# Last group of experts by output column, and layer-norm scale and shift from PSUM, in a transformer block with 32 experts

## The edit

For the last group only, a down load holds one block of 512 output columns with all 512 hidden rows of two experts, in place of a quarter of the rows with all columns. A partition receives it in pieces of 2 KB. TensorE transposes the hidden values in contiguous quarters to fit, works column block by column block, and runs `back` of a block after the matmuls of the next one. The last group stands outside the loop on every engine. After the experts TensorE writes the layer norm's gain (four banks) and the last two blocks of its bias (two banks) into PSUM, by matmuls of a row of ones with one row of `ln_gb`. VectorE reads them there. GpSimd adds the bias to chunks 0, 1, 4, 5, VectorE to 2, 3, 6, 7.

```diff
+    w_down_last = w_down[0].rearrange("(i v u) (j p) d -> i v p u j d", v=2, u=2, p=P)[QUADS - 1]
...
-        BIAS_POOL, BIAS_DVE = ((0, 3, 4, 1, 2, 5), (0, 1, 3, 4, 6)), ((6, 7), (2, 5, 7))
+        BIAS_POOL, BIAS_DVE = ((0, 3, 4, 1, 2, 5), (0, 1, 4, 5)), ((6, 7), (2, 3, 6, 7))
...
+        def spread_gain(c):
+            return bank[4 + c][:, :]
+
+        def spread_bias(c):
+            return bank[c - 2][:, :]
...
@@ SyncE
-            pairs(1, 0)
+            groups(1, QUADS - 1, 0)
+            for g in range(UNITS):
+                sp.wait_ge(duo_used, UNITS * (QUADS - 1) + (g - PLACES + 1 + (g == UNITS - 1)))
+                place, arrived, _ = later_place(0, g)
+                if g < GATE_UP:
+                    load_duo(QUADS - 1, g, place, arrived)
+                else:
+                    c, v = divmod(g - GATE_UP, 2)
+                    sp.dma_start(place.rearrange("p u (j n) -> p u j n", j=FT),
+                                 w_down_last[v][:, :, :, 512 * c:512 * c + 512]).then_inc(arrived, 16)
...
@@ ScalarE
                 for c in (0, 2, 3):
-                        if c == 3:
-                            act.wait_ge(duo_used, UNITS * i + UNITS)
+                    if last or c == 3:
+                        act.wait_ge(duo_used, UNITS * i + (GATE_UP + 2 * c + 2))
...
@@ VectorE
+                if last:
+                    dve.wait_ge(duo_used, UNITS * i + (GATE_UP + 4))
+                else:
                     dve.wait_ge(down_mm, 3 * i + 2)
...
-            dve.wait_ge(ln_in, 64)
             for n in range(TA * 4):
-                gain2(n)
+                dve.wait_ge(spread, n % 4 + 1)
+                ln_gain(dve, 1, y, n, spread_gain, gained_dve)
                 if n in BIAS_DVE[1]:
-                    ln_bias(dve, 1, y, n, out_dve)
+                    dve.wait_ge(spread, n % 4 + 3)
+                    dve.wait_ge(gained_dve[1], n + 1)
+                    dve.tensor_tensor(chunk(y, n), chunk(y, n), spread_bias(n % 4), ALU.add).then_inc(out_dve[1], 1)
...
@@ TensorE
-                    last = pe.transpose(bank[0][:, P * j:P * j + P], hid[:, j:DE:FT], ident)
+                    last = pe.transpose(bank[0][:, P * j:P * j + P],
+                                        hid[:, P * j:P * j + P] if by_columns else hid[:, j:DE:FT], ident)
...
+                for c in range(4 if by_columns else 0):
+                    w = [duo(GATE_UP + 2 * c), duo(GATE_UP + 2 * c + 1)]
+                    for j in range(FT):
+                        for u in range(QUAD):
+                            to, cols = quarter(bank[4 + c], u)
+                            last = mm(to, hid_t[:, j, cols], w[u // 2][:, u % 2, 512 * j:512 * j + 512],
+                                      start=(j == 0), stop=(j == FT - 1))
...
+                    if c > 0:
+                        back(c - 1)
...
-                for c in range(4):
+                for c in range(3 if by_columns else 0, 4):
                     back(c)
...
-            experts(0, 1)
-            overflow_rounds(pe, most, lambda r: experts(r, 0))
+            experts(0, 1, QUADS - 1)
+            quad_of_experts(QUADS - 1, 0, lambda g: later_place(QUADS - 1, g), True)
+            overflow_rounds(pe, most, lambda r: experts(r, 0, QUADS))
+
+            pe.wait_ge(ln_in, 64)
+            for c in range(4):
+                mm(spread_gain(c), ones[0:1, :], ln_gb[0:1, 0, 512 * c:512 * c + 512],
+                   start=True, stop=True).then_inc(spread, 1)
+            pe.wait_ge(ln_step, 4)
+            for c in (2, 3):
+                mm(spread_bias(c), ones[0:1, :], ln_gb[0:1, 1, 512 * c:512 * c + 512],
+                   start=True, stop=True).then_inc(spread, 1)
```

More of the change, by code:

```diff
@@ L295, in hybrid_block @@
         back_mm, y_added, y_stats = sem("back_mm"), sem("y_added"), sem("y_stats")
+        spread = sem("spread")
         GAIN_POOL, GAIN_DVE = ((0, 3, 4), ()), ((1, 2, 5, 6, 7), (0, 1, 2, 3, 4, 5, 6, 7))
-        BIAS_POOL, BIAS_DVE = ((0, 3, 4, 1, 2, 5), (0, 1, 3, 4, 6)), ((6, 7), (2, 5, 7))
+        BIAS_POOL, BIAS_DVE = ((0, 3, 4, 1, 2, 5), (0, 1, 4, 5)), ((6, 7), (2, 3, 6, 7))
         def chunk(buf, n):
@@ L447, in _, with groups @@
                 early_duo(g)
-            def pairs(first, before):
-                with sp.Fori(first, QUADS) as group:
+            def groups(first, end, before):
+                with sp.Fori(first, end) as group:
                     for g in range(UNITS):
@@ L456, in pairs @@
                         load_duo(group, g, place, arrived)
-            pairs(1, 0)
+            groups(1, QUADS - 1, 0)
[8 more added lines that the diff above has]
+                                 w_down_last[v][:, :, :, 512 * c:512 * c + 512]).then_inc(arrived, 16)
             def more(r):
-                pairs(0, r * (UNITS * QUADS))
+                groups(0, QUADS, r * (UNITS * QUADS))
             overflow_rounds(sp, most, more)
@@ L703, in _ @@
             act.activation(e_exp, e_off, ACT.Exp).then_inc(route_exp, 1)
[L705 to L721, removed]
-                        if c == 3:
-                            act.wait_ge(duo_used, UNITS * i + UNITS)
-                        else:
-                            act.wait_ge(down_mm, 3 * i + (c + 1))
-                        copy(y_slots[:, 512 * c:512 * c + 512], bank[4 + c][:, :]).then_inc(slots_act, 1)
@@ new lines, in quad_of_experts @@
+            def quad_of_experts(i, last):
+                for b in (0, 2):
+                    act.wait_ge(gather_mm, 4 * i + b + 1)
+                    copy(xg[:, 4 * b:4 * b + 4, :].rearrange("p k s -> p (k s)"), bank[4 + b][:, :]).then_inc(xg_act, 1)
+                act.wait_ge(gt_mm, i + 1)
+                copy(gated_t[:, :, :].rearrange("p a t -> p (a t)"), bank[1][:, 0:T]).then_inc(gt_ready, 1)
+                act.activation(scratch[:, :], cst[:, C_ONE:C_ONE + 1], ACT.Silu).then_inc(silu_table, 1)
+                act.wait_ge(silu_table, i + 1)
+                act.wait_ge(duo_used, UNITS * i + GATE_UP)
+                act.activation(silu, bank[2][:, :], ACT.Silu).then_inc(silu_ready, 1)
+                act.wait_ge(hidt_mm, i + 1)
+                copy(hid_t[:, :, :].rearrange("p j s -> p (j s)"), bank[0][:, :]).then_inc(hidt_ready, 1)
+                for c in (0, 2, 3):
+                    if last or c == 3:
+                        act.wait_ge(duo_used, UNITS * i + (GATE_UP + 2 * c + 2))
+                    else:
+                        act.wait_ge(down_mm, 3 * i + (c + 1))
+                    copy(y_slots[:, 512 * c:512 * c + 512], bank[4 + c][:, :]).then_inc(slots_act, 1)
@@ L728, in _, with experts @@
+            def experts(base, n):
+                with act.Fori(0, n) as p:
+                    quad_of_experts(base + p, False)
             most = fullest(act)
-            experts(0)
-            overflow_rounds(act, most, lambda r: experts(QUADS * r))
+            experts(0, QUADS - 1)
+            quad_of_experts(QUADS - 1, True)
+            overflow_rounds(act, most, lambda r: experts(QUADS * r, QUADS))
             act.wait_ge(ln_stat, 2)
@@ L1016, in _ @@
                 dve.sem_inc(ahead, AHEAD)
[L1018 to L1031, removed]
-                    dve.wait_ge(down_mm, 3 * i + 2)
[L1033 to L1047, removed]
@@ new lines, in quad_of_experts @@
+            def quad_of_experts(p, base, slots, extra_hots, last):
+                i = base + p
+                for b in (1, 3):
+                    dve.wait_ge(gather_mm, 4 * i + b + 1)
+                    dve.tensor_copy(xg[:, 4 * b:4 * b + 4, :].rearrange("p k s -> p (k s)"),
+                                    bank[4 + b][:, :]).then_inc(xg_dve, 1)
+                dve.wait_ge(silu_ready, i + 1)
+                dve.tensor_tensor(hid, silu, bank[3][:, :], ALU.mult).then_inc(hid_ready, 1)
+                one_hots(p + 1, slots)
+                dve.wait_ge(onehot_ready, i + extra_hots)
+                gated_hots(p + 1)
+                if last:
+                    dve.wait_ge(duo_used, UNITS * i + (GATE_UP + 4))
+                else:
+                    dve.wait_ge(down_mm, 3 * i + 2)
+                dve.tensor_copy(y_slots[:, 512:1024], bank[5][:, :]).then_inc(slots_dve, 1)
+                dve.wait_ge(y_init, TA * 4)
+                dve.wait_ge(y_stats, 8 * i + AHEAD)
+                for n in range(9):
+                    if n < 8:
+                        c, a = divmod(n, TA)
+                        part = y[:, a, 512 * c:512 * c + 512]
+                        dve.wait_ge(back_mm, 8 * i + n + 1)
+                        dve.tensor_tensor(part, part, bank[n % 4][:, :], ALU.add).then_inc(y_added, 1)
+                    if n > 0:
+                        c, a = divmod(n - 1, TA)
+                        dve.wait_ge(y_added, 8 * i + (n + AHEAD))
+                        dve.bn_stats(stats[:, a, c, :], y[:, a, 512 * c:512 * c + 512]).then_inc(y_stats, 1)
@@ L1049, in _, with experts @@
```

(46 more changed lines are left out.)

## The program it belongs to

```python
hid = jax.nn.silu(jnp.einsum('td,edf->tef', xt, w_gate)) * jnp.einsum('td,edf->tef', xt, w_up)
hid = hid * gates[:, :, None].astype(hid.dtype)
y = jnp.einsum('tef,efd->td', hid, w_down)          # w_down: (32, 512, 2048)
...
y = (xf - mu) * lax.rsqrt(var + NORM_EPS) * g.astype(jnp.float32) + b.astype(jnp.float32)   # _layernorm
...
h = _layernorm(DEEPNORM_ALPHA * h + moe, ln2_g[l], ln2_b[l])
```

## Baseline

| what | value |
|---|---|
| time, median of 3 | 1424.94 us (1424.17 to 1426.01) |
| profiled execution: its time | 1425.23 us |
| profiled execution: span of the trace | 1423.5 us |
| TensorE matmul busy | 73% |
| VectorE busy | 28% |
| ScalarE busy | 19% |
| GpSimd busy | 18% |
| bytes moved, mean rate over the span | 467.07 MB, 328 GB/s |
| rate in most slices from 500 us on | 421 to 423 GB/s |
| last down load issued / its matmuls begin | 1364.03 us / 1388.49 us |

### One profiled run, no edit

One profiled execution on the slowest core, in us unless ns is written; L12 is line 12 of the kernel. 1 busy time (PEld: TensorE's weight loads), 2 busy tenths in 40 slices (PEclk: granted clock), 3 DMA queues, 4 the chain that ended last, 5 costly groups with the idle time before them and its releaser, 6 DMA issues.

```text
span 1423.5 us, 15745 instructions
## 1 busy us (share of the span) xinstructions
PE 1033.5 (73%) x6508; PEld 614.8 (43%) x6508; DVE 403.0 (28%) x587; ACT 277.0 (19%) x426; POOL 253.0 (18%) x105
## 2 busy tenths in 40 slices
PE   7789888888997867865865865685596586668553
PEld 6678877777785513411421431241142143124211
DVE  5565666566645202000300300200030030011006
ACT  4254554545533100000100100000010010000002
POOL 3555554554733120000000000000000000000002
PEclk8899998999998888978978988898897888879876
DMA  9453444524956799999999999999999999999992
GB/s 287 101 139 88 115 118 119 146 93 152 365 186 282 282 421 421 421 421 421 422 422 422 422 422 422 422 422 422 422 422 422 422 422 423 422 422 422 422 422 107
DMA packets 133875, 467.07 MB, mean 328 GB/s; under 512 B 5072, under 2 KB 72656, under 8 KB 84176
## 3 DMA queue, kind: packets, MB, share of 16 engines
q1 hardware_dynamic: 132976, 466.51, 83.4%
q10 hardware_dynamic: 864, 0.06, 0.0%
HBM read 464.45 MB, written 2.10 MB: 328 GB/s over the span
## 4 chain that ended last, share of the span: by engine, by line
DMA 48%; PE 34%; DVE 11%; issue 4%; SPq 2%; ACT 1%; DVEq 0%; ACTq 0%; POOL 0%
DMA attention<-in_w_exp_down 16%; DMA ring<-in_w_exp_down 14%; DMA ring<-in_w_exp_up 13%; PE bank L1328 6%; PE bank L1373 6%; DMA attention<-in_w_exp_gate 4%; PE bank L1313 3%; PE bank L1117 3%; DVE attention L842 3%; PE bank L1118 2%; PE bank L1119 2%; DVE small L801 2%; PE bank L1146 2%; PE bank L1148 2%; PE bank L1147 2%
## 5 line engine op out<-in xcount | busy, mean ns | idle before, releaser
L1328 PE MATMUL bank<-ring,ot_arena 128*32 128x512 f32 x1536 | 236.5, 772 | 148.7 <-DMA ring<-in_w_exp_up 120.4
L1373 PE MATMUL bank<-ring,xt_arena 128*32 128x512 f32 x768 | 130.8, 843 | 110.5 <-DMA ring<-in_w_exp_down 110.5
L1328 PEld LDWEIGHTS bank<-ring,ot_arena 128*32 128x32 f32 x1536 | 61.6, 137 | 313.9 <-issue 313.8
L486 POOL TENSOR_TENSOR ring_r<-ring,ring_r 128x2048 fp32r<-128x2048 f32 x36 | 166.6, 4641 | 69.3 <-ACT ring_r L552 69.3
L528 POOL TENSOR_TENSOR small<-small,cst 128x2 f32<-128x2 f32 x2 | 1.4, 714 | 924.6 <-DVE small L902 924.6
L1117 PE MATMUL bank<-hx_r,ring_r 128*128 128x256 f32 x512 | 152.8, 298 | 7.9 <-issue 7.9
L1118 PE MATMUL bank<-ln_gb_r,ring_r 128*128 128x256 f32 x512 | 148.9, 291 | 0.0
L1119 PE MATMUL bank<-hx_r,ring_r 128*128 128x256 f32 x512 | 148.4, 290 | 0.0
L1373 PEld LDWEIGHTS bank<-ring,xt_arena 128*32 128x32 f32 x768 | 36.2, 146 | 204.9 <-issue 204.9
L1313 PEld LDWEIGHTS bank<-ot_arena,hx 128*128 128x128 f32 x512 | 114.1, 311 | 19.6 <-issue 18.7
L1313 PE MATMUL bank<-ot_arena,hx 128*128 128x128 f32 x512 | 116.6, 386 | 2.7 <-DVE hx L330 2.7
(11 more groups left out here) (195 smaller groups left out, 1315.3 us busy)
## 6 DMA issues: line engine op xcount, KB each, us to landing
ring<-in_w_exp_up SPq DMA_DIRECT2D x62, 2048.0 KB, 29.3
ring<-in_w_exp_down SPq DMA_DIRECT2D x48, 2048.0 KB, 29.5
ring<-in_w_exp_gate SPq DMA_DIRECT2D x34, 2048.0 KB, 30.5
ring<-in_w_in SPq DMA_DIRECT2D x32, 1024.0 KB, 9.0
attention<-in_w_exp_gate SPq DMA_DIRECT2D x15, 2048.0 KB, 26.1
ln_gb<-in_w_exp_gate SPq DMA_DIRECT2D x15, 2048.0 KB, 21.7
ring<-in_w_out SPq DMA_DIRECT2D x16, 1024.0 KB, 5.1
ln_gb<-in_w_exp_down SPq DMA_DIRECT2D x8, 2048.0 KB, 30.9
```

Source lines behind the costliest of these rows:

```text
L486: pool.tensor_tensor(w_lo(4 * u + c), ring[:, 4 * u + c, :], w_hi(c), ALU.subtract).then_inc(lo_ready[c], 1)
L1328: last = mm(to, xg[:, k, cols], w[u // 2][:, u % 2, DE * kk:DE * kk + DE], start=(k == 0), stop=(k == KD - 1))
L1373: last = mm(to, hid_t[:, j, cols], w[u // 2][:, u % 2, 512 * c:512 * c + 512], start=(j == 0), stop=(j == FT - 1))
```

## Timing with the edit

The kernel needs nearly the same time, 0.17% less.

Over 22 runs each, the kernel before took 1425.07 us in the median (1422.66 to 1426.24) and the changed kernel 1422.35 us (1420.59 to 1426.17). The ratio is 0.9983, 95% interval 0.9977 to 0.9990: 0.17% faster, or 2.7 us between the medians. The forecast was 4.8 us; the time lies inside its range. But the forecast gave 0.73 to a gain of over 0.2%, and the measured median lies within 0.2%, which it gave 0.18; the interval has room for either.

What follows compares the result with a forecast made beforehand. The prediction took the kernel as bound by weight loads until 1388.49 us, then a serial tail of about 35 us. Its terms summed as 1424.9 - 4.8 - 3.5 + 3.5 = 1420.1 us, range 1416.0 to 1424.5.

Steps and rivals of the forecast that it cites:

- The way back gives 4.8 us: After the last weight landing: four pairs of VectorE additions and statistics remain instead of eight, 1.19 us each, 4.8 us less.
- The matmuls ahead of it: After the last landing: the last column's matmuls, as many as the last unit's before, again take about 6.09 us.
- The layer norm gives 3.5 us: Last layer norm, 12.1 us: twelve VectorE operations at 0.67 us, about 8.6 us with mutual waits; 3.5 us less.
- GpSimd's own additions: Last layer norm: GpSimd's four additions at 1.64 us end by about the same time as VectorE's operations.
- The loads in 2 KB pieces cost 3.5 us, all on the path: Last group's down loads: 388 GB/s against 422, 16.8 MB in 43.3 us in place of 39.8; 3.5 us more.
- The change acts from the last group's down weights on: The change was taken to act from the last group's down weights, about 1345 us, to the end.
- The end behind the last addition stays as it was: From the last layer norm addition to the span's end: unstated assumption, with no term in the sum.

## Review

### Why the prediction was right in its direction, and what it missed

The change made the kernel 2.7 us faster (1425.07 to 1422.35 us, ratio 0.9983, interval 0.9977 to 0.9990) where 4.8 us were forecast. **The cause of the gain is the layer norm that reads its scale and half its shift from PSUM.** With that part alone the kernel took 1421.45 us against 1424.93, ratio 0.9976 (0.9968 to 0.9985), as much as the whole change. The column part (the last group's down weights loaded and worked on by output column) does shorten the way from the last landing to the layer norm by 4.4 us, and its own loads (3.5 us) and code (1.7 us) take that back: with the column part alone the kernel took 1425.50 us against 1424.93, ratio 1.0006 (0.9997 to 1.0014).

Step by step, "trace" meaning the stretches of the profiled executions:

- *The way back gives 4.8 us, as four pairs of addition and statistics take the place of eight.* Right in mechanism, a little too large. From the end of the last down matmuls to the first multiplication by the gain it took 14.14 us before and 9.71 us in the changed kernel, 4.4 us less, and each of the six other kernels built for this study has one of these two values in its trace, by the order of its matmuls. The matmuls ahead of it were taken as unchanged, and their time is TensorE's clock's: 6.09 us before at a mean granted clock of 0.59, 6.54 us in the changed kernel's trace at 0.55, and 5.22 us at 0.69 in that of the changed kernel with one load made smaller (the gain, which TensorE spreads, brought as one row; 1422.27 us). With them the step gave 4.0 us in the one trace and 5.3 in the other.
- *The layer norm gives 3.5 us.* Right in mechanism and size: 12.1 us became 8.5. VectorE's multiplications took 0.68 us each beside GpSimd's work, where one of before took 1.67, and its additions 0.69 in place of 1.63. The Trainium skill says why in "SBUF — State Buffer", section "Who interferes with whom": a VectorE instruction with two SBUF inputs contends with a GpSimd one that reads SBUF, and one with at most one SBUF input, outside VectorE's 2-port modes, doesn't. By that rule the PSUM operand frees VectorE, and the trace agrees (1.67 against 0.68 us). GpSimd's own additions became shorter too, about 1.27 us each in place of 1.64, where 1.64 had been taken.
- *The loads in 2 KB pieces cost 3.5 us, all on the path.* Right. From the use of the last gate-and-up load to that of the last down load it took 39.75 us before and 43.28 after, at 387 GB/s in place of 422. With 8 KB pieces put back and all else as changed (the last group then multiplies other weights, at the same work and bytes), it took 39.79 us, and the kernel 1419.09 us, ratio to before 0.9961 (0.9949 to 0.9974).
- *The change acts from the last group's down weights on.* This step failed. To treat the last group in its own way the change writes it out behind the loop, and the gate-and-up loads of that group already land 1.7 us later (939.6 us in place of 937.9 after the first expert load issued into the ring). With TensorE's last group alone moved out of the loop the count was 939.5; with that of SyncE, ScalarE and VectorE, and not TensorE's, 938.1. The former fetches two 16 KB packets of instructions from 1285 to 1330 us and the latter none. The second of the two makes the delay: from the load that lands next on, one of the sixteen parts of each load comes 1.3 us behind all others. In all five kernels with such a packet the last part of the next load came 1.0 to 1.4 us behind the even pace of the loads before it; in the other three that pace went on.
- *The end behind the last addition stays as it was.* This was left unsaid, and it failed: from the end of the last addition to the end of the span it took 2.7 us before and 3.4 after. The stores take longer to land. The views of the stores' line, before and then changed:

```profile
DMA to landing us min/median/max: 2.1/2.1/2.2
```

```profile
DMA to landing us min/median/max: 2.3/2.5/2.9
```

That the stores follow each other more closely is half of it at most. With the layer norm part alone, and so with close stores, the end took 3.0 us; with TensorE's last group alone outside the loop, and the stores as far apart as before, 2.9. Only kernels with both read 3.4. Why is open.

The sum by the traces, from unrounded times: 1.7 + 3.5 - 4.0 - 3.6 + 0.7 = -1.6 us for the profiled execution. With the last matmuls at 5.22 us it is -2.9. The measured -2.7 lies between. With them at the 6.09 us of before it is -2.0. The forecast's -4.8 differs from that by the two terms that it left out, 1.7 and 0.7 us, and by 0.4 of the way back. That the time came out inside the range is owed to the width of the range: the two left-out terms took half of the forecast gain.

How a fetch delays the loads: the total rate doesn't show it. From 1285 to 1300 us it was 421 GB/s with a packet in the kernel with TensorE's last group moved out, and 421 without one in the kernel with the other engines' group moved out (423 before). The sixteen signals by which a load reports its parts as landed, kept in the trace, show it: each packet puts one of them back by 1.5 us for good, and a load counts as landed only with the last. So a packet costs what its part now lags behind the slowest of the others, 0.14 us for the first and 1.31 for the second in the kernel with TensorE's last group alone outside the loop. That this part belongs to the DMA engine that carried the packet is the likely reading; the trace doesn't name the engine of either. Each packet took about 1.1 us by its record, and why its part falls back by 1.5 is open. The Trainium skill, in "DMA: Bandwidth & Descriptors", section "Queues, rings and completion order", has each DMA engine take turns between the queues that have work for it. By that, an instruction packet would hold back the loads on its own engine alone, and the trace agrees: one signal of sixteen is late, by 1.31 us. In "Advanced Engine Details and Errata", section "ISA Cache", it puts a cache line at 16 KB, 256 instructions; the packets here are of 16 KB. What such fetches cost in the kernel's time was seen in the landings alone: with TensorE's last group outside the loop the kernel's ratio was 1.0007 (0.9998 to 1.0016), which doesn't exclude no cost.

### What to carry to other kernels

Where a loop is bound by its loads, giving the last pass its own code isn't free: here TensorE's program for it was fetched in packets of instructions while the loads ran. Count the instruction packets in that stretch, and compare when the loads land from a point that both kernels share. The mean rate won't show such a delay, as one late part of sixteen holds up a whole load. If a better end needs a worse layout of the loads that bound the kernel, weigh the bytes by the rate of pieces of that size: here 16.8 MB at 387 in place of 422 GB/s took back 3.5 of 4.4 us, while the operands moved to PSUM gained 3.5 us by themselves and cost no load. Try the parts of a change one by one.

### What was not expected of the hardware

- One 16 KB packet of instructions for TensorE moved all later landings of 2 MB loads by 1.0 to 1.4 us, through one of a load's sixteen parts, with the total rate at 419 to 422 GB/s. The packet before it put back an early part by as much and moved the landings by 0.14 us or less.
- A load of 1024 pieces of 2 KB kept SyncE's issue waiting up to 18.59 us, and the rate didn't suffer (DMA share 1.05). The first rows of the changed kernel's SyncE timeline for the down loads:

```profile
1328.34 1.10 SPq L474 DMA_DIRECT2D ln_gb<-in_w_exp_down  x1
1329.48 18.59 SPq L474 DMA_DIRECT2D attention<-in_w_exp_down  x1
```

- 2 KB pieces ran at the same rate, 388 GB/s with TensorE, VectorE and GpSimd busy around them (the attention's output weights, in the kernel before) and 387 with TensorE busy for 55% and the others idle (the last down weights), so busy engines weren't what held that rate down.
